# Decode-token row products of two column halves in two column groups, and three smaller moves, in a GLA / MLA / PEER decoder step

**Profiler page.** How to read it: one execution, slowest core, us unless ns; L and a number is a source line. 1 busy time by engine, 2 the same in 40 slices (tenths; PEclk the granted TensorE clock), 3 DMA queues, 4 the chain that set the end, 5 groups by cost and what they waited for, 6 DMA issues and landing times. The chain is left out here.

```text
span 4380.5 us, 56269 instructions
## 1 busy us (share of the span) xinstructions
PE 3770.2 (86%) x17933; PEld 2890.3 (66%) x17933; DVE 2908.3 (66%) x6264; ACT 1394.7 (32%) x2274; POOL 1558.8 (36%) x1355
## 2 busy tenths in 40 slices
PE   6997869688999999999489857788579999999994
PEld 4543334367999999999246624344569999999993
DVE  2444558885777777777545512588967777777776
ACT  2100023395333333333112200233673333333331
POOL 0000012294454454455200042112864444544543
PEclk8997889798999999999779976899899999999997
DMA  7887855488899988898477786655468988889884
GB/s 267 278 279 256 282 178 204 156 333 294 301 311 313 305 311 312 304 313 280 152 246 237 220 297 210 217 191 170 176 232 283 312 305 312 309 308 312 308 304 138
DMA packets 482756, 1151.30 MB, mean 263 GB/s; under 512 B 45662, under 2 KB 252527, under 8 KB 479264
## 3 DMA queue, kind: packets, MB, share of 16 engines
q1 hardware_dynamic: 275060, 673.39, 44.7%
q0 software_dynamic: 102272, 366.71, 23.7%
q10 hardware_dynamic: 105296, 109.71, 7.6%
HBM read 952.54 MB, written 197.09 MB: 262 GB/s over the span
## 5 line engine op out<-in xcount | busy, mean ns | idle before, releaser
L1784 PE MATMUL ps<-h_parts_d,u_parts_d 128*128 128x384 f32 x6144 | 1081.3, 335 | 10.5 <-issue 10.5
L1784 PEld LDWEIGHTS ps<-h_parts_d,u_parts_d 128*128 128x128 f32 x6144 | 1072.4, 188 | 16.1 <-issue 11.3
L1796 PE MATMUL ps<-v_parts_d,a_parts_d 128*128 128x512 f32 x4608 | 1057.5, 390 | 0.0
L1796 PEld LDWEIGHTS ps<-v_parts_d,a_parts_d 128*128 128x128 f32 x4608 | 864.2, 188 | 177.0
L274 PE MATMUL ps<-ring,hT 128*128 128x512 f32 (+1 forms) x1344 | 602.5, 607 | 17.6 <-DMA arena<-in_peer_keyT 7.6
L1932 DVE TENSOR_TENSOR u_parts_d<-ring,u_parts_d 128x1024 fp32r<-128x1024 f32 x256 | 313.2, 1224 | 421.1 <-ACT u_parts_d L1831 421.1
L1901 POOL DMA_INDIRECT arena<-in_peer_v,arena x256 | 375.9, 1468 | 409.7 <-DVE arena L1970 351.2
L1833 ACT ACTIVATE v_parts_d<-ring 128x1024 fp32r<-128x1024 f32 x256 | 271.2, 1062 | 725.5 <-PE ps L1796 725.5
L274 PEld LDWEIGHTS ps<-ring,hT 128*128 128x128 f32 (+1 forms) x1344 | 241.5, 183 | 370.6 <-issue 357.6
L1901 POOL DMA_INDIRECT hT<-u_rows,arena x256 | 372.4, 1455 | 157.3 <-issue 97.5
L1901 POOL DMA_INDIRECT x<-in_peer_v,arena x64 | 221.7, 3465 | 504.2 <-DVE arena L1970 483.7
(11 more groups left out here) (306 smaller groups left out, 4075.6 us busy)
## 6 DMA issues: line engine op xcount, KB each, us to landing
ring<-in_peer_uT SPq DMA_DIRECT2D x256, 512.0 KB, 5.9
ring<-in_peer_v SPq DMA_DIRECT2D x256, 512.0 KB, 6.8
arena<-in_peer_uT SPq DMA_DIRECT2D x186, 512.0 KB, 5.5
u_rows<-arena SPq DMA_DIRECT2D x440, 128.0 KB, 4.0
ring<-in_ada_w SPq DMA_DIRECT2D x96, 512.0 KB, 7.6
gates_dense<-arena ACTq DMA_DIRECT2D x24, 2048.0 KB, 6.5
x<-gates_dense ACTq DMA_DIRECT2D x64, 768.0 KB, 12.2
u_rows<-arena SPq DMA_DIRECT2D x76, 512.0 KB, 6.4
```

The costliest lines, as they stand in the source:

```text
L1784: mm = e.matmul(ps[:, tt % 2, 0:ND], w[:, m], hR[:, v, k], start=(k == 0 and n == 0), stop=(k == KC - 1 and n == 2))
L1796: mm = e.matmul(ps[:, 2 + 2 * i + g, :], aR[:, a, tt, cols(i, P)], vR[:, tt, v, g * 512:(g + 1) * 512], start=(begins and n == 0), stop=(e ...
```

**Timings so far.**

- median of 3 runs: 4383.22 us (4380.03 to 4388.48)
- the profiled execution's own time: 4382.22 us
- its span in the profile: 4380.5 us
- PE busy: 3770.2 us, 86%
- DVE busy: 2908.3 us, 66%
- ACT busy: 1394.7 us, 32%
- POOL busy: 1558.8 us, 36%
- DMA: mean 263 GB/s

**Reference program.**

```python
def trunk(x, c, gla_init, mla_past, p):
    ...
    cond = jax.nn.silu(c)
    for l in range(DEPTH):
        j = l // 2
        mod = (cond @ p['ada_w'][l] + p['ada_b'][l])[:, None, :]
        shift1, scale1, gate1, shift2, scale2, gate2 = jnp.split(mod, 6, axis=-1)
        hm = x * (1 + scale1) + shift1
        if l % 2 == 0:
            out, s_fin = gla_mixer(hm, gla_init[j], p['gla_w_in'][j], p['gla_w_g2'][j],
                                   p['gla_b_g'][j], p['gla_norm_g'][j], p['gla_w_o'][j])
            ...
        else:
            out, ckv, kr = mla_mixer(hm, ...)
            ...
        x = layer_norm(ALPHA * x + gate1 * out, p['ln_g'][l, 0], p['ln_b'][l, 0])
        hf = x * (1 + scale2) + shift2
        ffn = peer(hf, p['peer_w_q'][l], p['peer_k1'][l], p['peer_k2'][l],
                   p['peer_u'][l], p['peer_v'][l])
        x = layer_norm(ALPHA * x + gate2 * ffn, p['ln_g'][l, 1], p['ln_b'][l, 1])

def gla_mixer(h, s0, w_in, w_g2, b_g, norm_g, w_o):
    q, k, v, r, gl = jnp.split(h @ w_in, [hk, 2 * hk, 2 * hk + hv, 2 * hk + 2 * hv], axis=-1)
    ...
    o, s_fin = gla_recurrence(heads(q) * (GLA_DK ** -0.5), heads(k), heads(v), heads(log_a), s0)
    o = (_standardize(o) * norm_g.astype(jnp.float32)).astype(h.dtype).reshape(B, T, hv)
    return (o * jax.nn.silu(r)) @ w_o, s_fin.astype(s0.dtype)
```

**Change tried.** The 32 decode tokens of two groups are multiplied side by side, the first group in PSUM rows 0 to 31, the second in rows 32 to 63 of one bank, so that the two go to two column groups of the array; a quarter of that work (two of eight steps) follows each 128-token tile of the second group. The slots of the weights are counted free as those quarters end: one after each of the first three, five after the fourth. The readers (ScalarE in GLA and latent, VectorE in close) take the two decode halves last. The adaLN rows of the GLA stage get their bias from a one-row matmul into the same bank, and ScalarE, not VectorE, copies them out. The end of the ada stage, and the end of the GLA stage, no longer wait for their last stores; later instructions do.

```diff
@@ -258,46 +258,58 @@
         class RowProduct:
 
 
-            def __init__(self, groups, first_slot):
-                self.base, self.first_slot = rows_plan[0], first_slot
+            def __init__(self, groups, first_slot, side_by_side=2):
+                self.base, self.first_slot, self.side_by_side = rows_plan[0], first_slot, side_by_side
                 rows_plan[0] += 4 * groups
                 self.slots = {}
 
-            def tile(self, pe, t, src, bank, row=0):
-
-                np_ = TILES[t][1]
+            def rows(self, g, t):
+
+                at = NS_TOK * (g % self.side_by_side) if t == NT - 1 else 0
+                return slice(at, at + TILES[t][1])
+
+            def tile(self, pe, g, t, src, bank):
+
                 for s in range(4):
                     if t == 0:
-                        self.slots[s] = ring.take(pe)
+                        self.slots[g, s] = ring.take(pe)
                     for kk in range(2):
                         k = 2 * s + kk
-                        mm = pe.matmul(ps[row:row + np_, bank, :], src[:, k, cols(t, np_)], self.slots[s][:, kk * 512:(kk + 1) * 512],
+                        mm = pe.matmul(ps[self.rows(g, t), bank, :], src[:, k, cols(t, P)], self.slots[g, s][:, kk * 512:(kk + 1) * 512],
                                        start=(k == 0), stop=(k == KC - 1))
-                    if t == NT - 1:
-                        mm.then_inc(used, 1)
-                if t < NT - 1:
-                    mm.then_inc(rows_made, 1)
-
-            def quarter(self, pe, slots, src, bank, row, s):
-
-                np_ = TILES[NT - 1][1]
+                mm.then_inc(rows_made, 1)
+
+            def samples(self, pe, two, s, src, bank):
+
+                t = NT - 1
                 for kk in range(2):
                     k = 2 * s + kk
-                    mm = pe.matmul(ps[row:row + np_, bank, :], src[:, k, cols(NT - 1, np_)], slots[s][:, kk * 512:(kk + 1) * 512],
-                                   start=(k == 0), stop=(k == KC - 1))
-                mm.then_inc(used, 1)
-
-            def group(self, pe, src, bank_of, before):
-                for t in range(NT):
-                    before(t)
-                    self.tile(pe, t, src, bank_of(t))
+                    for g in (2 * two, 2 * two + 1):
+                        mm = pe.matmul(ps[self.rows(g, t), bank, :], src[:, k, cols(t, NS_TOK)], self.slots[g, s][:, kk * 512:(kk + 1) * 512],
+                                       start=(k == 0), stop=(k == KC - 1), skip_group_check=True)
+                mm.then_inc(used, 1 if s < 3 else 5)
+
+            def two_groups(self, pe, two, src, bank_of, before):
+
+                for h in range(2):
+                    for t in range(NT - 1):
+                        before(h, t)
+                        self.tile(pe, 2 * two + h, t, src, bank_of(h, t))
+                        if h:
+                            if t == 0:
+                                before(0, NT - 1)
+                            self.samples(pe, two, t, src, bank_of(0, NT - 1))
 
             def wait(self, e, g, t):
 
                 if t < NT - 1:
                     e.wait_ge(rows_made, self.base + 4 * g + t + 1)
                 else:
-                    e.wait_ge(used, self.first_slot + 4 * (g + 1))
+                    e.wait_ge(used, self.first_slot + 8 * (g // 2 + 1))
+
+
+        UNITS_OF_TWO = [(0, t) for t in range(NT - 1)] + [(1, t) for t in range(NT - 1)] + [(0, NT - 1), (1, NT - 1)]
+        unit_at = lambda h, t: 5 * h + t if t < NT - 1 else NT - 1
 
         class RowsOfU:
 
...
@@ -427,13 +441,14 @@
         def stage_ada():
             A = Arena(arena_buf, arena_w)
             G6 = FIRST_ROWS
-            rows, bias = A(G6 * D), A(G6 * D)
+            rows, bias = A(G6 * D, at=first_rows_at), A(G6 * D)
             cT = A(KC, NSEQ)
             parts = A(2, D)
             cond = conditioning()
             base = reserve(G6 * RING)
             c_in, bias_in, cond_ready = mark("u_turn_in0", 16).sem, mark("ada_bias_io", 32).sem, mark("u_copied", 2).sem
             row_done, rows_saved = sem("mod_row_done"), bias_in
+            late["first_rows"] = (rows_saved, 32)
             colT_ps, colT_done = mark("u_turn_ps", 1).sem, mark("u_turned", 2).sem
             parts_done, rows_ps = mark("q_var__ada_parts", G6), mark("qT_ps__ada_rows_ps", G6)
 
@@ -451,7 +466,6 @@
 
                 e.wait_ge(row_done, G6)
                 e.dma_start(d["mod"][:, 0:G6 * D], rows[0:NSEQ]).then_inc(rows_saved, 16)
-                e.wait_ge(rows_saved, 32)
 
             def act(e):
                 e.wait_ge(c_in, 16)
...
@@ -666,15 +683,15 @@
                 else:
                     if (l, which) == (0, 0):
                         e.wait_ge(x_in, 32 * NT)
-                    for t, np_ in TILES:
+                    for t, np_ in TILES[:4]:
                         residual(t, np_, 0)
                         turner.turn(e, HEAD_TURNS + 2 * t, HEAD_TURNS + 2 * t + 2)
                 for t, np_ in TILES:
-                    if w_o is None:
+                    if w_o is None or t == NT - 1:
                         residual(t, np_, 0)
                     residual(t, np_, 1)
                     if w_o is not None:
-                        turner.turn(e, HEAD_TURNS + 2 * t + 10, HEAD_TURNS + 2 * t + 12)
+                        turner.turn(e, HEAD_TURNS + 2 * t + 8, HEAD_TURNS + 2 * t + (10 if t < 4 else 12))
                     statistics(t, np_)
                     if t:
                         gain(*TILES[t - 1])
...
@@ -773,13 +791,14 @@
 
                 def bias_in(r):
                     q = (FIRST_ROWS + r) * D
-                    e.dma_start(mod_row(r), d["ada_b"][:, q:q + D].broadcast_to([NSEQ, D])).then_inc(mod_io.sem, 16)
+                    e.dma_start(mod_row(r)[0:1], d["ada_b"][:, q:q + D]).then_inc(mod_io.sem, 16)
 
                 def row_out(r):
                     q = (FIRST_ROWS + r) * D
                     e.wait_ge(*rows_done(2 * r + 2))
                     e.dma_start(d["mod"][:, q:q + D], mod_row(r)).then_inc(mod_io.sem, 16)
 
+                e.wait_ge(*late["first_rows"])
                 state_in(0)
                 state_in(1)
                 bias_in(0)
@@ -793,17 +812,23 @@
                 state_in(3)
                 e.dma_start(d["o_gla_p"].rearrange("h k v -> k h v"),
                             states[:, NCHUNK % 3].rearrange("p (h v) -> p h v", h=GH)).then_inc(sp_out, 16)
-                for h in range(GH):
+                def state_out(h):
                     e.wait_ge(ds_done, NCHUNK + 4 * (h + 1))
                     v = S0_of(h).rearrange("p (b v) -> p b v", b=DEC_B)
                     e.dma_start(d["o_gla_s"][:, h].rearrange("b k v -> k b v"), v).then_inc(s_out[h % 2], 16)
+
+                for h in range(GH - 1):
+                    state_out(h)
                 e.wait_ge(*mod_io(16 * MROWS))
-                for r in range(MROWS):
+                for r in range(MROWS - 1):
                     row_out(r)
-                for h in range(2):
-                    e.wait_ge(s_out[h], 32)
-                e.wait_ge(*mod_io(16 * 2 * MROWS))
-                e.wait_ge(sp_out, 16)
+                e.wait_ge(*mod_io(16 * (2 * MROWS - 1)))
+                e.wait_ge(s_out[0], 32)
+                e.wait_ge(s_out[1], 16)
+                state_out(GH - 1)
+                row_out(MROWS - 1)
+
+            late["last_row"], late["last_state"], late["state"] = mod_io(16 * 2 * MROWS), (s_out[1], 32), (sp_out, 16)
 
             def pe(e):
                 def head_product(m):
@@ -855,11 +880,12 @@
                 e.wait_ge(qk_done, 8)
 
                 e.wait_ge(B_done, NT)
-                for g in range(4):
-                    def bank_free(t):
-                        if 5 * g + t >= 8:
-                            e.wait_ge(vr_done, 5 * g + t - 7)
-                    vr.group(e, hT, lambda t: bank_vr(g, t), bank_free)
+                for two in range(2):
+                    def bank_free(h, t):
+                        u = 9 * two + unit_at(h, t)
+                        if u >= 8:
+                            e.wait_ge(vr_done, vr_read(u - 8))
+                    vr.two_groups(e, two, hT, lambda h, t: bank_vr(2 * two + h, t), bank_free)
 
                 e.wait_ge(kd_done, 4)
                 e.wait_ge(vr_done, 20)
@@ -885,8 +911,12 @@
 
                 def mod_fold(i):
 
+                    r, h = divmod(i, 2)
+                    e.wait_ge(*mod_io(16 * (r + 1)))
                     e.wait_ge(*parts_done(i + 1))
-                    e.matmul(ps[0:NS_TOK, 4, :], K["fold"], parts, start=True, stop=True).then_inc(rows_ps.sem, 1)
+                    e.matmul(ps[0:NS_TOK, 4, :], K["fold"], parts, start=True, stop=False)
+                    e.matmul(ps[0:NS_TOK, 4, :], K["chunk"][0:1, 0:NS_TOK], mod_row(r)[0:1, h * 512:(h + 1) * 512],
+                             start=False, stop=True).then_inc(rows_ps.sem, 1)
 
```

(116 more changed lines are left out.)

**Predicted.** In GLA's value and gate rows it took VectorE's turns, waiting for DMA, as the bound, not TensorE, busy without a gap. Terms -20 - 4 - 5 - 8 + 16 = -21 gave 4362 us, range 4338 to 4386.

**After the run.** Run time went down by 0.62%.

The changed kernel takes 4357.78 us (median of 4 runs, 4354.15 to 4362.83), the kernel before 4385.26 us (4 runs, 4380.03 to 4388.48): a ratio of 0.9938, 95% interval 0.9922 to 0.9954. The profiled execution took 4358.95 us, its span is 4357.3 us.

What follows compares the result with a forecast made beforehand.

Steps and rivals of the forecast that it cites:

- The slots that come free late in GLA: GLA's value and gate rows: SyncE waits for slots one by one ahead of turn 26; the copies slip by about 16 us.
- the value and gate rows gain nothing there: GLA: the 13.9 us saved on TensorE buy nothing, since VectorE's turns wait for DMA and release the copies later.
- The adaLN rows on ScalarE: GLA stage: adaLN products wait 33.8 us for VectorE's sums; ScalarE takes them, eight bias matmuls (7 us) come in; counted -20.
- the GLA stage's end: After GLA: dropping the wait for GpSimd gives 5 of 7.5 us, counted -5.
- The closes and the latent rows: Two closes and the latent stage: turns block there too, so they give perhaps 8 of 21 us, counted -8.
- -4 for GpSimd's wait: After the ada stage: the wait for GpSimd gives 4 of 4.42 us.

**Why the prediction was right, and where its sum was not.**

The prediction said 4362 us, 21 less than before, and 4357.78 was measured, 27.5 less: the direction and the size hold. The sum behind it does not: the largest term was missing, and others had the wrong size or sign. That the total came near is luck.

**The main cause: the searches, which the sum left out.** The same edit that pairs the decode halves elsewhere pairs them in the two searches, and there it paid: 14.0 and 14.6 us, together more than the measured 27.5. Made alone in the kernel before, the search's pairing took it from 4383.65 to 4352.87 us (ratio 0.9928, 0.9911 to 0.9945). The prediction put this stage at nothing and gave no reason. At first sight VectorE, which ranks the keys there, looks like the limit (211.8 us busy of 285), but TensorE is busy 219.7 of the same 285 us, and in an item (one 128-token tile of query rows and one quarter of the decode tokens' product) of 13.52 us it waits only 1.09 us (0.69 and 0.40). After the change VectorE's busy time was the same to 0.01 us, TensorE's 14.9 less, and the stage 14.0 shorter. TensorE set the pace. Of the 14 us, about 8 are four quarters fewer (2.03 us each by the spacing of the items, 13.52 to 11.49) and 7 the decode tile of the last group; about 1 was lost again, in part to new waits for ScalarE (0.31 and 0.46 us). A quarter of two halves side by side takes 1.91 us where a quarter of one took 1.90, so the second half is free. The Trainium skill ("TensorE: Matmul & The Clock Gate", section "Measured speedup vs the span model") gives 2.38 times for three column groups. No run here has three; two gave 2.0 times, and four gave 3.6 (1.93 us for eight matmuls of 0.867).

**The slots that come free late in GLA: right mechanism, larger size.** The prediction said that the value and gate rows gain nothing there, as the turns wait for DMA, and that SyncE, standing at loads whose slots are freed one by one, delays the turns by 16 us. The copies of `ke` behind the turns came 23.3 us late. Turn 26 began 19.0 us late (212.60 against 193.58), behind a gap of 25.03 us, and 4.3 more were lost by turn 51. With the weight loads spread between the turns the next loads in SyncE's order stood in the same way and half the loss stayed (4348.68 us); with both moved no wait for slots was left, the copies began 26.1 us sooner and the kernel took 4339.26 us, 18.5 less. So it is the order of SyncE's waits, and not the bytes, that the new freeing of slots runs into. The Trainium skill ("DMA: Bandwidth & Descriptors", section "Anatomy of one DMA — SWDGE (gpsimd) path"), on transfers that GpSimd issues, says that a wait for a semaphore happens on the issuing sequencer before dispatch. SyncE's 25.3 us at the ring's loads agree. Undoing the pairing in this stage alone gave 4343.95 us, 14 less: the edit costs time here.

**The adaLN rows on ScalarE: right; the GLA stage's end: nothing to be seen.** The prediction counted -20 for the rows and -5 for the stage's end that no longer waits for its last stores; the stretch from the `ke` copies to the close became 25.6 us shorter (188.14 to 162.57). With the sums back on VectorE alone the kernel took 4378.88 us, 21 more, and the stretch 185.0 us. So the rows gave nearly all of it. Without the waits TensorE was granted 0.74 of its full clock in the stretch (a mean of its two levels), not 0.69, and the products of these rows took 18.5 us, not 24.5. The -5 are not there: in the changed kernel 6.8 us of waiting for the close's weights stand in place of the 7.5 us for GpSimd, and in three other kernels with this edit TensorE waited for GpSimd again, 4.38 to 6.50 us.

**The closes and the latent rows: wrong sign.** The prediction expected 8 us less, of the 21 that it thought TensorE would save there; TensorE's rows became 5.8, 4.7 and 6.2 us shorter, but the stages took 4.5, 3.5 and 2.1 us more, an error of 18. The step that failed is "they give perhaps 8 of 21": VectorE and its turns set the end of a close, not TensorE. In the first close TensorE was done with its rows at 538 us, not at 546, and yet the close ended later (570.20 against 567.89). The new order put four turns in a row ahead of the last tile's statistics, with 2.73 and 3.64 us of waiting for DMA. With the turns spread 10 and 10 over each close the two closes were 4.8 us shorter. Where the other 3 us of the closes and the 2.1 us of the latent rows come from is not shown; that the decode tile is now read last may have a part in it.

**The end of the ada stage: nothing.** The prediction counted -4 for GpSimd's wait. The wait fell from 4.42 to 2.70 us, but TensorE was itself done 1.9 us later (42.42 against 40.49), which accounts for it; the next stage began no sooner (45.12 against 44.91). Over the other kernels with this edit it began between 44.05 and 46.34 us, so a gain of 4 us is not there and a smaller one not to be seen.

The total was near because the missing -28.6 us stood against some 30 us of errors the other way: 18 in the closes and latent rows, 7 in GLA's rows, 5 up to GLA's first row. The parts tried one by one agree with this roughly: -30.8 for the search, -21 for the adaLN rows, +14 for the pairing in GLA and +9 for the order of the turns (not all of it in the closes) add up to -29, beside the measured -27.5.

**What to carry to other kernels.**

Cost a shared helper's change in every stage that calls it: ask there which engine's busy time fills the repeated item, since in a stage where two engines are both near 75% busy the one that seems to do the main work need not set the pace. Packing work moves the moment at which buffers come free; follow who waits for them, and what that queue would have issued next, because a load that waits in order holds up all that the same engine issues behind it. Where an engine's tail sets a stage's end, work that can be moved (the turns) belongs in front of the tail, evenly. And check a sum that came out right term by term: here a gain of 28.6 us that was left out and some 30 us of losses cancelled.

**What was not expected of the hardware.**

Two groups of eight matmuls in the ada stage (from 16.4 and 32.7 us) took 3.48 and 3.64 us in the changed kernel's execution where that of the kernel before had 1.92 for each, with the same instructions. For the second the granted clock shows why: 0.50 from 32.7 to 34.6 us (the level of 1.2 GHz), where the kernel before was granted 1.00 (2.4 GHz). TensorE had waited 7.79 us for weights ahead of the group in front of it, and 9.34 us there in the kernel before, so the length of that wait alone does not explain the lower clock. For the first the profile gives 1.00 in both, so that one stays open.

The transfers ran at different rates under the same order of GLA's rows and loads: 318 GB/s (143 to 285 us) in the kernel before, and 305 in the changed kernel with that order put back, where the copies of `ke` began 12.1 us later, 2.9 of them from the start of the rows. Two kernels with the same instructions up to there differ less, 318 and 312 GB/s and 143.7 and 145.7 us from the rows to the copies. So the remaining 7 us or more are beyond the scatter that was seen, and their cause is not shown.
